# Output projection: the last two weight chunks' units in another order, the mean step without the root, cache copies at the attention heads' ends

## The chip, the cores and the metric

One core of one Trainium2 chip. The metric is device time in microseconds of one execution of the kernel. Before the change it is 959.69 us, the median of three runs (959.18 to 961.02). TensorE does matmuls, VectorE and ScalarE move and transform data, POOL (GpSimd) computes small things and issues some stores, SP issues most transfers.

## The reference

One inference step of a hybrid layer on 512 prompt tokens and 8 x 8 sample tokens, in float32. The input projection feeds two branches, dilated sliding-window attention (three groups of window and dilation, four heads) and retention (four heads). Both are gated, projected, merged and sent through one output projection and a LayerNorm:

```
out = (jax.nn.sigmoid(ga) * y_a + jax.nn.sigmoid(gb) * y_b) @ w_o
z = (DEEPNORM_ALPHA * x + out).astype(jnp.float32)
zm = jnp.mean(z, axis=-1, keepdims=True)
zv = jnp.mean(jnp.square(z - zm), axis=-1, keepdims=True)
y = ((z - zm) * lax.rsqrt(zv + EPS) * ln_g.astype(jnp.float32) + ln_b.astype(jnp.float32)).astype(x.dtype)
```

The outputs also hold the updated key/value caches: for each of 8 sample sequences and each window (128, 512, 2048 rows), the cache rows from DEC_T = 8 on move up by 8 and the new rows follow. The part that only moves is a copy from one DRAM tensor to another.

## The kernel before

**Matmuls.** Each float32 operand is split into a high part (xh, wh, uh) and a low part (xl, wl, ul), and three matmuls (high x high, high x low, low x high) are added up in a PSUM bank. Weights come in chunks of 1024 x 256. SP loads a chunk in two halves of 512 KB into `raw`; for each half ScalarE writes the high part to `wh` (L1235) and VectorE the low part to `wl` (L1478). There are two pairs wh/wl (chunks alternate) and only one raw, so SP loads a half of the next chunk (L391, L401) once VectorE has made the low part of the same half of the current chunk.

**Stages.** A: four attention heads (`stage_a` on SP, `attention_head` elsewhere), six weight chunks each. B: four retention heads over the caches. C: eight tiles of gates and branch projections. D: the output projection with the LayerNorm.

**Stage D.** w_o is taken in four chunks n = 0 to 3 of 256 columns. A unit (n, t) is the product for one chunk and one token tile: t = 0 to 3 are 128 prompt tokens with 24 matmuls, t = 4 are the 64 sample tokens with 16 matmuls, whose high and low rows are stacked in one operand. There are 20 units, v = 5n + t, chunk after chunk; unit v uses PSUM bank v % 8, and from v = 8 on waits until unit v - 7 and all before are evacuated (`ou_free`). For each unit VectorE computes z = ALPHA * z + bank (L1989, for t = 4 also L1993) and its statistics (L1996). With the last chunk it also aggregates the statistics to mean and variance (L1999), POOL makes 1/sqrt(var + EPS) in two steps (L729, L730), and VectorE, one tile later, does `normalise`: the mean step (z - mean) * ln_g (L1973), which waits for POOL's root, and the root step * rstd + ln_b (L1975). ScalarE's queue then stores the tile (L1465).

ScalarE makes the high part of chunk 1 when the branch products of stage C are done, that of chunk 2 after all five units of chunk 0, that of chunk 3 after all ten units of chunks 0 and 1, since those use the same wh.

**SP around stage D.** SP's queue is in order. Before stage D's end it issues: chunk 1; z (the input x again, 2.3 MB), ln_g and ln_b (512 KB each as they land); three copies for sequence 3 (2720, 672 and 160 KB); chunk 2; chunk 3; six more such copies. These nine copies are sequence b = 3 of the caches (b from `D_COPY_B` = 3 to `A_COPY_B` - 2 = 3):

```
for x in {1: (0,), 2: (), 3: (1, 2)}[n]:
    for b in range(D_COPY_B, A_COPY_B - 1):
        rows(2, b, x * 680, 680)
```

**SP in stage A.** At a head's end SP loads chunk 0 of the next head, and then issues six copies (504 and 120 KB for each of sequences 0 to 2). After the next chunk's load (chunk 1 of the next head) a copy of 2040 KB follows. POOL stores a head's new V rows at its end from a queue of its own; VectorE's first copy into kv of the next head (L1528) waits at L1579 for `kv_out`, which POOL gives when these stores have landed.

Of the kernel before, what the change touches and what calls it, by code (L numbers as in the profile page):

```python
# [25 lines left out]
ALU = mybir.AluOpType  # L26
# [3 lines left out]
P = 128  # L30
# [26 lines left out]
CW = 256  # L57
# [140 lines left out]
def bass_hybrid_step(nc, x_prompt, x_sample, cache128, cache512, cache2048, state_ret, w_in, w_pa, w_pb, w_o,  # L198
# [6 lines left out]
    with ExitStack() as ctx:  # L205
# [3 lines left out]
        def sem(name):  # L209
            return ctx.enter_context(nc.semaphore(name))  # L210
# [184 lines left out]
        def _(sp):  # L395
# [48 lines left out]
            def stage_a(h, last, first=False):  # L444
# [17 lines left out]
                else:  # L462
                    columns(h * A_CH + 6, (h * DH + (DH + OFF_K), h * DH + (DH + OFF_K + 512)), DH)
                for b in range(D_COPY_B):
                    rows(1, b, h * 126, 126)
                    rows(0, b, h * 30, 30)
# [130 lines left out]
            for n in range(1, 4):  # L597
                out_chunk(C0_O + n, n)
                if n == 1:
# [3 lines left out]
                    for dst, src in ((lng, ln_g), (lnb, ln_b)):  # L603
                        sp.dma_start(dst[:, :], src.rearrange("(a d) -> a d", a=1).to_broadcast([P, D_MODEL]))\
                            .then_inc(ln_in, 16)
                for x in {1: (0,), 2: (), 3: (1, 2)}[n]:
                    for b in range(D_COPY_B, A_COPY_B - 1):
                        rows(2, b, x * 680, 680)
                        rows(1, b, x * 168, 168)
                        rows(0, b, x * 40, 40)  # L610
            sp.wait_ge(copied, 16 * (H * 3 * D_COPY_B + RH * 4 + KT_N * 3 * (DEC_B - A_COPY_B) + 9 * (A_COPY_B - 1 - D_COPY_B)))


        @block.gpsimd
        def _(pool):
# [109 lines left out]
            own.after(pool.memset(zhf[:, :], -0.5))  # L725
            for t in range(TT):
                m = P if t < QBLK else NS
                pool.wait_ge(zvar_done, t + 1)
                own.after(pool.tensor_scalar(zrs[0:m, t:t + 1], zmv[0:m, t, 1:2], EPS, None, ALU.add))  # L729
                tt(zrs[0:m, t:t + 1], zrs[0:m, t:t + 1], zhf[0:m, t:t + 1], ALU.pow).then_inc(zrstd_done, 1)  # L730
# [3 lines left out]
        def _(pe):  # L734
# [493 lines left out]
        def _(act):  # L1228
# [241 lines left out]
        def _(dve):  # L1470
# [498 lines left out]

            def normalise(t):  # L1970
# [7 lines left out]
            for n in range(4):  # L1978
                if n < 3:
                    low(C0_O + n + 1, (n + 1) % 2)  # L1980
                if n == 0:
                    dve.wait_ge(z_in, 32)
                    dve.wait_ge(ln_in, 32)
                for t in range(TT):
                    v = n * TT + t
                    m = P if t < QBLK else NS
                    dve.wait_ge(ou_done, v + 1)
                    o = z[0:m, t, n * CW:(n + 1) * CW]
                    i = dve.scalar_tensor_tensor(out=o, in0=o, scalar=ALPHA, in1=bank[v % 8][0:m, 0:CW],  # L1989
                                                 op0=ALU.mult, op1=ALU.add)  # L1990
                    if t == QBLK:
                        own.after(i)
                        i = tt(o, bank[v % 8][NS:P, 0:CW], o, ALU.add)  # L1993
                    i.then_inc(ou_free, 1)
                    dve.wait_ge(ou_free, v + 1)
                    i = dve.bn_stats(zst[0:m, t, 6 * n:6 * n + 6], o)  # L1996
                    if n == 3:
                        own.after(i)
                        dve.bn_aggr(zmv[0:m, t, :], zst[0:m, t, :]).then_inc(zvar_done, 1)  # L1999
                        if t:  # L2000
                            normalise(t - 1)
# [28 lines left out]
```

## Time and profile before

| what | value |
|---|---|
| median of 3 runs | 959.69 us (959.18 to 961.02) |
| the profiled execution's own time | 964.06 us |
| its span, first to last instruction | 962.0 us |
| TensorE matmul busy | 927.8 us (96%) |
| VectorE busy | 561.2 us (58%) |
| ScalarE busy | 319.9 us (33%) |
| POOL busy | 205.5 us (21%) |
| moved by DMA | 219.86 MB, mean 229 GB/s |

In the rows PE is TensorE, PEld its weight loads, DVE VectorE, ACT ScalarE; a q behind a name (SPq) is the queue of that engine's sequencer. Times in the answers of the trace count from the span's start. The duration of a matmul in the rows includes its way through the array; matmuls overlap.

### The profile page before, as it was taken

What the parts mean: (1) busy time and instruction counts of PE and PEld (TensorE: products, weight loads), DVE (VectorE), ACT (ScalarE), POOL (GpSimd) and SP (SyncE); (2) the same over time, 40 slices, a digit from 0 to 9 for tenths busy, and PEclk for the clock granted to TensorE, in tenths of its full rate; (3) what the DMA queues carried; (4) which work ended last, traced back from release to release, by engine and by line L of the source; (5) the groups of instructions that cost most, each with busy time, mean ns of one, the idle gap of its engine ahead of it and who ended that gap; (6) DMA issues with size and microseconds to landing.
All of it is one profiled execution on the core that took longest, in us unless ns stands there. A gap on an engine that the chain in (4) does not pass through costs nothing.

```text
span 962.0 us, 19653 instructions
## 1 busy us (share of the span) xinstructions
PE 927.8 (96%) x7048; PEld 862.4 (90%) x7048; DVE 561.2 (58%) x1021; ACT 319.9 (33%) x505; POOL 205.5 (21%) x171
## 2 busy tenths in 40 slices
PE   7998999999999999999999999999989999999984
PEld 6997999999999999997887887887859999999984
DVE  4348634763386338656777786786785333333357
ACT  4123412440244024243443453442454232222110
POOL 0036102710271037151132124123110000000004
PEclk8999999999999999999999999999999999999988
DMA  7997589658964896262972783793687977777984
GB/s 208 209 282 276 191 161 279 219 180 167 278 225 165 168 279 229 81 243 99 310 263 105 254 309 122 251 324 113 218 313 246 294 258 257 246 263 266 325 296 171
DMA packets 162522, 219.86 MB, mean 229 GB/s; under 512 B 8336, under 2 KB 136080, under 8 KB 160656
## 3 DMA queue, kind: packets, MB, share of 16 engines
q1 hardware_dynamic: 157776, 205.90, 69.8%
q0 software_dynamic: 4048, 11.02, 3.6%
q10 hardware_dynamic: 656, 2.36, 0.7%
q8 instruction: 28, 0.46, 0.2%
q14 instruction: 14, 0.11, 0.0%
HBM read 206.53 MB, written 100.01 MB: 319 GB/s over the span
## 4 chain that ended last, share of the span: by engine, by line
PE 87%; DVE 5%; DMA 4%; issue 1%; ACT 1%; POOL 0%; POOLq 0%; SPq 0%; DVEq 0%; ACTq 0%
PE bank L742 20%; PE bank L744 19%; PE bank L743 19%; PE bank L737 6%; PE bank L1031 6%; PE bank L772 4%; PE bank L863 3%; PE bank L838 2%; DMA raw<-in_w_o_dram 2%; PE bank L1076 2%; PE bank L1067 1%; PE bank L992 1%; DVE part_l L1702 1%; DMA xn<-in_x_prompt_dram 1%; PE bank L1009 1%
## 5 line engine op out<-in xcount | busy, mean ns | idle before, releaser
L742 PE MATMUL bank<-xh,wh 128*128 128x288 f32 x640 | 192.2, 300 | 1.4 <-DVE vn L1540 1.3
L744 PE MATMUL bank<-xh,wl 128*128 128x288 f32 x640 | 188.6, 295 | 0.0
L743 PE MATMUL bank<-xl,wh 128*128 128x288 f32 x640 | 188.5, 294 | 0.0
L742 PE MATMUL bank<-wh,xh 128*128 128x256 f32 x640 | 186.3, 291 | 0.7 <-DVE qk L1668 0.6
L744 PE MATMUL bank<-wh,xl 128*128 128x256 f32 x640 | 181.7, 284 | 0.0
L743 PE MATMUL bank<-wl,xh 128*128 128x256 f32 x640 | 181.7, 284 | 0.0
L1478 DVE TENSOR_TENSOR wl<-raw,wh 128x1024 fp32r<-128x1024 f32 (+1 forms) x104 | 132.5, 1306 | 21.4 <-ACT wh L1235 20.3
L1235 ACT ACTIVATE wh<-raw 128x1024 fp32r<-128x1024 f32 (+1 forms) x104 | 102.2, 1019 | 83.1 <-PE bank L772 34.1
L742 PEld LDWEIGHTS bank<-wh,xh 128*128 128x128 f32 x640 | 123.4, 193 | 3.0 <-DVE qk L1668 0.8
L743 PEld LDWEIGHTS bank<-wl,xh 128*128 128x128 f32 x640 | 123.4, 193 | 1.1
L742 PEld LDWEIGHTS bank<-xh,wh 128*128 128x128 f32 x640 | 120.2, 188 | 3.9 <-issue 2.1
L744 PEld LDWEIGHTS bank<-wh,xl 128*128 128x128 f32 x640 | 123.3, 193 | 0.0
L743 PEld LDWEIGHTS bank<-xl,wh 128*128 128x128 f32 x640 | 120.2, 188 | 0.2
L744 PEld LDWEIGHTS bank<-xh,wl 128*128 128x128 f32 x640 | 120.1, 188 | 0.0
L645 POOL TENSOR_TENSOR far<-far,qrow 128x1024 f32<-128x1024 f32 x32 | 82.0, 2598 | 64.5 <-ACT qrow L1290 64.5
L1369 ACT ACTIVATE part_h<-cslot 128x512 fp32r<-128x512 f32 x104 | 60.1, 624 | 74.3 <-PE bank L1031 69.2
L1702 DVE TENSOR_TENSOR part_l<-cslot,part_h 128x512 fp32r<-128x512 f32 x104 | 68.0, 697 | 19.4 <-ACT part_h L1369 19.1
L1954 DVE TENSOR_TENSOR uc<-bank,sgc 128x288 f32<-128x288 f32 x32 | 14.5, 457 | 96.0 <-PE bank L744 94.6
L1528 DVE COPY kv<-bank 128x256 f32<-128x256 f32 x48 | 20.2, 422 | 57.8 <-PE bank L744 57.8
L632 POOL DMA_DIRECT2D out_dram<-kv x24 | 17.3, 720 | 141.4 <-DVE vn L1540 141.4
L1031 PE MATMUL bank<-part_h,pm 128*64 128x512 f32 x104 | 44.0, 423 | 2.7 <-DVE part_l L1702 2.7
L772 PE MATMUL bank<-wh,xh 128*128 128x256 f32 x160 | 39.7, 287 | 2.2 <-DVE kv L1528 2.2
(217 smaller groups left out, 1755.7 us busy)
## 6 DMA issues: line engine op xcount, KB each, us to landing
raw<-in_w_in_dram SPq DMA_DIRECT2D x128, 256.0 KB
cslot<-in_cache_kv_w_dram SPq DMA_DIRECT2D x32, 1024.0 KB, 6.1
out_dram<-in_cache_kv_w_dram SPq DMA_DIRECT2D x32, 1020.0 KB, 10.4
out_dram<-in_cache_kv_w_dram SPq DMA_DIRECT2D x12, 2040.0 KB, 10.0
far<-in_cache_kv_w_dram SPq DMA_DIRECT2D x32, 512.0 KB, 10.7
raw<-in_w_in_dram SPq DMA_DIRECT2D x16, 512.0 KB
out_dram<-in_cache_kv_w_dram SPq DMA_DIRECT2D x3, 2720.0 KB, 18.7
out_dram<-in_cache_kv_w_dram SPq DMA_DIRECT2D x16, 504.0 KB, 5.3
```

The source lines that it names most:

```text
L645: tt(a, a, qrow[:, :].rearrange("p (a e) -> p a e", a=1).to_broadcast([P, FAR_PIECE, DH]), ALU.mult).then_inc(far_prod, 1)
L737: return pe.transpose(out, in_, ident[0:k, 0:k])
L742: pe.matmul(out, lhs[0](k), rhs[0](k), start=(k == 0), stop=False)
L743: pe.matmul(out, lhs[0](k), rhs[1](k), start=False, stop=False)
L744: last = pe.matmul(out, lhs[1](k), rhs[0](k), start=False, stop=(k == n - 1))
L772: last = pe.matmul(out, pair[:, k, 0:P], part(k), start=(k == 0 and n == 0), stop=(k == KT_N - 1 and n == 1))
L863: last = pe.matmul(bank[2][:, 0:P], pt[bi % 2][:, x * P:(x + 1) * P], kv[:, k, (G + g) * DH:(G + g + 1) * DH], start=(x == 0), stop=(x == ...
L1031: last = pe.matmul(bank[4][0:BLK, :], probs, part[i % 3][0:n, :], start=(i == 0 and part is part_h), stop=(i == TILES and part is part_l))
L1235: act.activation(wh[par][:, s * HW:s * HW + n], wraw[s][:, 0:n], ACT.Copy).then_inc(w_high, 1)
L1369: act.activation(part_h[i % 3][:, :], cslot[s][:, k, :], ACT.Copy).then_inc(part_high, 1)
L1478: tt(wl[par][:, s * HW:s * HW + n], wraw[s][:, 0:n], wh[par][:, s * HW:s * HW + n].bitcast(F32), ALU.subtract).then_inc(w_low, 1)
L1702: tt(part_l[i % 3][:, :], src[:, :], part_h[i % 3][:, :].bitcast(F32), ALU.subtract)\
```

## The change

1. The ten units of chunks 2 and 3 are issued in an interleaved order, by a table `OUT_UNITS`: (2,0), (2,1), (3,0), (2,4), (3,1), (2,2), (3,4), (3,2), (2,3), (3,3). v is now the place in the table, so PSUM banks and waits follow it. Tiles finish in the order 0, 1, 4, 2, 3 (`FINISHED`), and POOL's roots and the stores go in that order.
2. `normalise` is split. The mean step (`centre`) follows a tile's aggregate and waits only for that (`zvar_done`); the root step waits for POOL and the mean step (`z_centred`), and is placed behind the statistics of the next unit.
3. The nine copies of sequence 3 leave stage D. At each attention head's end three more copies are issued (2040, 504 and 120 KB, 2.66 MB), the large one first.

```diff
+OUT_UNITS = ([(n, t) for n in range(2) for t in range(TT)]
+             + [(2, 0), (2, 1), (3, 0), (2, 4), (3, 1), (2, 2), (3, 4), (3, 2), (2, 3), (3, 3)])
+FINISHED = [t for n, t in OUT_UNITS if n == 3]
...
-                for b in range(D_COPY_B):
+                for b in range(D_COPY_B, A_COPY_B - 1):
+                    rows(2, b, h * 510, 510)
+                for b in range(A_COPY_B - 1):
                     rows(1, b, h * 126, 126)
                     rows(0, b, h * 30, 30)
...
-                for x in {1: (0,), 2: (), 3: (1, 2)}[n]:
-                    for b in range(D_COPY_B, A_COPY_B - 1):
-                        rows(2, b, x * 680, 680)
-                        rows(1, b, x * 168, 168)
-                        rows(0, b, x * 40, 40)
...
-            for t in range(TT):
+            for x, t in enumerate(FINISHED):
                 m = P if t < QBLK else NS
-                pool.wait_ge(zvar_done, t + 1)
+                pool.wait_ge(zvar_done, x + 1)
...
-            for n in range(4):
+            for v, (n, t) in enumerate(OUT_UNITS):
+                if v < 2:
+                    continue
                 chunk_ready(C0_O + n)
-                for t in range(2 if n == 0 else 0, TT):
-                    v = n * TT + t
-                    if v >= 8:
-                        pe.wait_ge(ou_free, v - 7)
-                    rows_of(bank[v % 8][:, 0:CW], uh, ul, t, n % 2).then_inc(ou_done, 1)
+                if v >= 8:
+                    pe.wait_ge(ou_free, v - 7)
+                rows_of(bank[v % 8][:, 0:CW], uh, ul, t, n % 2).then_inc(ou_done, 1)
...
+            def centre(x):
+                t = FINISHED[x]
                 m = P if t < QBLK else NS
-                dve.wait_ge(zrstd_done, t + 1)
-                own.after(dve.scalar_tensor_tensor(out=z[0:m, t, :], in0=z[0:m, t, :], scalar=zmv[0:m, t, 0:1],
-                                                   in1=lng[0:m, :], op0=ALU.subtract, op1=ALU.mult))
+                dve.scalar_tensor_tensor(out=z[0:m, t, :], in0=z[0:m, t, :], scalar=zmv[0:m, t, 0:1],
+                                         in1=lng[0:m, :], op0=ALU.subtract, op1=ALU.mult).then_inc(z_centred, 1)
+
+            def normalise(x):
+                t = FINISHED[x]
+                m = P if t < QBLK else NS
+                dve.wait_ge(zrstd_done, x + 1)
+                dve.wait_ge(z_centred, x + 1)
                 dve.scalar_tensor_tensor(out=z[0:m, t, :], in0=z[0:m, t, :], scalar=zrs[0:m, t:t + 1],
                                          in1=lnb[0:m, :], op0=ALU.mult, op1=ALU.add).then_inc(y_done, 1)
...
+                i = dve.bn_stats(zst[0:m, t, 6 * n:6 * n + 6], o)
+                if pending is not None:
+                    normalise(pending)
+                    pending = None
+                if n == 3:
+                    own.after(i)
+                    dve.bn_aggr(zmv[0:m, t, :], zst[0:m, t, :]).then_inc(zvar_done, 1)
+                    pending = FINISHED.index(t)
+                    dve.wait_ge(zvar_done, pending + 1)
+                    centre(pending)
+            normalise(pending)
```

VectorE, the end of the program, before: from (3,3)'s statistics through the last unit, (3,4).

```order
L1996 BN_STATS zst<-z 128x6 [waits ou_free]
L1999 BN_AGGR zmv<-zst 128x2 [waits dve_l]
L1973 SCALAR_TENSOR_TENSOR z<-z,zmv,lng 128x1024 [waits zrstd_done]
L1975 SCALAR_TENSOR_TENSOR z<-z,zrs,lnb 128x1024 [waits dve_l]
L1989 SCALAR_TENSOR_TENSOR z<-z,bank 64x256 [waits ou_done]
L1993 TENSOR_TENSOR z<-bank,z 64x256 [waits dve_l]
L1996 BN_STATS zst<-z 64x6 [waits ou_free]
L1999 BN_AGGR zmv<-zst 64x2 [waits dve_l]
L1973 SCALAR_TENSOR_TENSOR z<-z,zmv,lng 128x1024 [waits zrstd_done]
L1975 SCALAR_TENSOR_TENSOR z<-z,zrs,lnb 128x1024 [waits dve_l]
L1973 SCALAR_TENSOR_TENSOR z<-z,zmv,lng 64x1024 [waits zrstd_done]
L1975 SCALAR_TENSOR_TENSOR z<-z,zrs,lnb 64x1024 [waits dve_l]
```

The same place in the changed kernel: from (3,2)'s mean step through (2,3) and (3,3), the last units (lines of the changed kernel).

```order
L1974 SCALAR_TENSOR_TENSOR z<-z,zmv,lng 128x1024 [waits zvar_done]
L1995 SCALAR_TENSOR_TENSOR z<-z,bank 128x256 [waits ou_done]
L2002 BN_STATS zst<-z 128x6 [waits ou_free]
L1982 SCALAR_TENSOR_TENSOR z<-z,zrs,lnb 128x1024 [waits z_centred,zrstd_done]
L1995 SCALAR_TENSOR_TENSOR z<-z,bank 128x256 [waits ou_done]
L2002 BN_STATS zst<-z 128x6 [waits ou_free]
L2008 BN_AGGR zmv<-zst 128x2 [waits dve_l]
L1974 SCALAR_TENSOR_TENSOR z<-z,zmv,lng 128x1024 [waits zvar_done]
L1982 SCALAR_TENSOR_TENSOR z<-z,zrs,lnb 128x1024 [waits z_centred,zrstd_done]
```

Before, the last unit is followed by four 1024-wide steps, now by two, and the mean step no longer waits for `zrstd_done`.

SP, the end of the first attention head, before: the two half loads of the next head's first chunk (four transfers) and the copies.

```order
L401 DMA raw<-in_w_in_dram 128x4x128 [waits w_low]
L401 DMA raw<-in_w_in_dram 128x4x128
L431 DMA out_dram<-in_cache_kv_w_dram 16x8064
L431 DMA out_dram<-in_cache_kv_w_dram 16x1920
L431 DMA out_dram<-in_cache_kv_w_dram 16x8064
```

And now:

```order
L405 DMA raw<-in_w_in_dram 128x4x128 [waits w_low]
L405 DMA raw<-in_w_in_dram 128x4x128
L435 DMA out_dram<-in_cache_kv_w_dram 32x16320
L435 DMA out_dram<-in_cache_kv_w_dram 16x8064
L435 DMA out_dram<-in_cache_kv_w_dram 16x1920
```

A copy of 32 x 16320 numbers (2040 KB) stands between the loads and the smaller copies, of which there are eight now instead of six.

## Rows read from the trace of the kernel before

**Rows 1.** The page, part 4: the chain that ended last, by engine.

```profile
PE 87%; DVE 5%; DMA 4%; issue 1%; ACT 1%; POOL 0%; POOLq 0%; SPq 0%; DVEq 0%; ACTq 0%
```

**Rows 2.** Stretches: busy us by engine (x instructions), granted clock, DMA share, GB/s.

```profile
916.30:919.00 2.70, 0.01 (x1) 0.00 (x0) 2.45 (x2) 1.17 (x2) 0.00 (x0) 0.90 0.02 5
919.00:925.80 6.80, 6.76 (x33) 6.76 (x34) 6.20 (x13) 2.12 (x2) 0.00 (x0) 0.54 1.04 363
925.80:948.60 22.80, 22.45 (x193) 22.25 (x191) 13.69 (x27) 0.00 (x0) 6.23 (x6) 1.00 0.84 281
948.60:962.00 13.40, 0.00 (x0) 0.00 (x0) 9.27 (x12) 0.00 (x0) 5.41 (x4) 0.65 0.38 137
```

**Rows 3.** TensorE, timeline: start, us, operation [idle before <- releaser].

```profile
919.04 0.58 PE L742 MATMUL bank<-wh,uh 128*128 128x256 f32 x1 [2.73 <-DVE wl L1478]
...
947.98 0.27 PE L772 MATMUL bank<-wl,uh 128*128 128x256 f32 x1
```

**Rows 4.** ScalarE, timeline, stage D.

```profile
916.67 1.06 ACT L1235 ACTIVATE wh<-raw 128x1024 fp32r<-128x1024 f32 x1 [0.26 <-DMA raw<-in_w_o_dram]
```

**Rows 5.** SP queue, timeline, stage D.

```profile
892.80 1.81 SPq L431 DMA_DIRECT2D out_dram<-in_cache_kv_w_dram  x3
895.01 24.46 SPq L401 DMA_DIRECT2D raw<-in_w_o_dram  x4
```

**Rows 6.** The page, part 6: transfers, KB each, median us to landing.

```profile
cslot<-in_cache_kv_w_dram SPq DMA_DIRECT2D x32, 1024.0 KB, 6.1
...
out_dram<-in_cache_kv_w_dram SPq DMA_DIRECT2D x3, 2720.0 KB, 18.7
...
out_dram<-z ACTq DMA_DIRECT2D x4, 512.0 KB, 2.7
```

**Rows 7.** VectorE, timeline, stage D.

```profile
903.02 0.42 DVE L1989 SCALAR_TENSOR_TENSOR z<-z,bank 128x256 f32<-128x256 f32 x1 [6.96 <-DMA lnb<-in_ln_b_dram]
...
933.36 0.42 DVE L1989 SCALAR_TENSOR_TENSOR z<-z,bank 128x256 f32<-128x256 f32 x1 [1.92 <-PE bank L744]
...
935.23 0.41 DVE L1989 SCALAR_TENSOR_TENSOR z<-z,bank 64x256 f32<-64x256 f32 x1 [0.98 <-PE bank L772]
...
952.82 0.26 DVE L1999 BATCH_NORM_AGGREGATE zmv<-zst 64x2 f32<-64x24 f32 x1
...
954.24 1.28 DVE L1975 SCALAR_TENSOR_TENSOR z<-z,zrs,lnb 128x1024 f32<-128x1024 f32 x1
955.98 1.28 DVE L1973 SCALAR_TENSOR_TENSOR z<-z,zmv,lng 64x1024 f32<-64x1024 f32 x1 [0.46 <-POOL zrs L730]
957.29 1.28 DVE L1975 SCALAR_TENSOR_TENSOR z<-z,zrs,lnb 64x1024 f32<-64x1024 f32 x1
```

**Rows 8.** Stretches after the second attention head ends.

```profile
196.00:204.00 8.00, 8.00 (x70) 7.95 (x68) 6.53 (x13) 5.63 (x7) 0.21 (x1) 1.00 0.30 81
204.00:212.00 8.00, 8.00 (x66) 8.00 (x65) 5.03 (x8) 0.41 (x1) 0.10 (x1) 1.00 1.03 351
212.00:220.00 8.00, 8.00 (x68) 8.00 (x68) 2.63 (x6) 3.70 (x4) 0.43 (x1) 1.00 0.02 4
```

**Rows 9.** POOL, timeline, stage D.

```profile
939.38 0.23 POOL L729 TENSOR_SCALAR zrs<-zmv 128x1 f32<-128x1 f32 x1 [48.53 <-DVE zmv L1999]
939.69 0.57 POOL L730 TENSOR_TENSOR zrs<-zrs,zhf 128x1 f32<-128x1 f32 x1
...
953.16 1.12 POOL L729 TENSOR_SCALAR zrs<-zmv 64x1 f32<-64x1 f32 x1 [1.19 <-DVE zmv L1999]
954.37 1.58 POOL L730 TENSOR_TENSOR zrs<-zrs,zhf 64x1 f32<-64x1 f32 x1
```

**Rows 10.** SP, ScalarE, VectorE, timelines, where the third head begins.

```profile
204.43 0.58 SPq L431 DMA_DIRECT2D out_dram<-in_cache_kv_w_dram  x1
...
214.60 2.01 ACT L1235 ACTIVATE wh<-raw 128x1024 fp32r<-128x1024 f32 x2
...
216.12 0.42 DVE L1528 COPY kv<-bank 128x256 f32<-128x256 f32 x1 [1.14 <-PE bank L744]
```

More of the change, by code:

```diff
@@ L378, in bass_hybrid_step @@
         zvar_done, zrstd_done, y_done = sem("zvar_done"), sem("zrstd_done"), sem("y_done")
+        z_centred = sem("z_centred")
         y_stored, copied = sem("y_stored"), sem("copied")
@@ L605, in _ @@
                             .then_inc(ln_in, 16)
-                for x in {1: (0,), 2: (), 3: (1, 2)}[n]:
-                    for b in range(D_COPY_B, A_COPY_B - 1):
-                        rows(2, b, x * 680, 680)
-                        rows(1, b, x * 168, 168)
-                        rows(0, b, x * 40, 40)
-            sp.wait_ge(copied, 16 * (H * 3 * D_COPY_B + RH * 4 + KT_N * 3 * (DEC_B - A_COPY_B) + 9 * (A_COPY_B - 1 - D_COPY_B)))
+            sp.wait_ge(copied, 16 * (H * 3 * (A_COPY_B - 1) + RH * 4 + KT_N * 3 * (DEC_B - A_COPY_B)))
         @block.gpsimd
@@ L1459, in _ @@
             high(C0_O + 3, 1, lambda: act.wait_ge(ou_done, 2 * TT))
-            for t in range(TT):
+            for x, t in enumerate(FINISHED):
                 m = P if t < QBLK else NS
-                act.wait_ge(y_done, t + 1)
+                act.wait_ge(y_done, x + 1)
                 dst = y_prompt[0, t * P:(t + 1) * P, :] if t < QBLK else y_sample.rearrange("b t d -> (b t) d")
@@ L1967, in _ @@
             dve.sem_inc(ul_done, KT_N)
-            def normalise(t):
+            def centre(x):
+                t = FINISHED[x]
                 m = P if t < QBLK else NS
-                dve.wait_ge(zrstd_done, t + 1)
-                own.after(dve.scalar_tensor_tensor(out=z[0:m, t, :], in0=z[0:m, t, :], scalar=zmv[0:m, t, 0:1],
-                                                   in1=lng[0:m, :], op0=ALU.subtract, op1=ALU.mult))
+                dve.scalar_tensor_tensor(out=z[0:m, t, :], in0=z[0:m, t, :], scalar=zmv[0:m, t, 0:1],
+                                         in1=lng[0:m, :], op0=ALU.subtract, op1=ALU.mult).then_inc(z_centred, 1)
@@ L1975, in normalise @@
+            def normalise(x):
[3 more added lines that the diff above has]
+                dve.wait_ge(z_centred, x + 1)
                 dve.scalar_tensor_tensor(out=z[0:m, t, :], in0=z[0:m, t, :], scalar=zrs[0:m, t:t + 1],
                                          in1=lnb[0:m, :], op0=ALU.mult, op1=ALU.add).then_inc(y_done, 1)
[L1978 to L2001, printed above, removed]
@@ L2002, in _ @@
-            normalise(TT - 1)
+            low(C0_O + 1, 1)
+            dve.wait_ge(z_in, 32)
+            dve.wait_ge(ln_in, 32)
+            pending = None
+            for v, (n, t) in enumerate(OUT_UNITS):
+                if v in (TT, 2 * TT):
+                    low(C0_O + 1 + v // TT, (1 + v // TT) % 2)
+                m = P if t < QBLK else NS
+                dve.wait_ge(ou_done, v + 1)
+                o = z[0:m, t, n * CW:(n + 1) * CW]
+                i = dve.scalar_tensor_tensor(out=o, in0=o, scalar=ALPHA, in1=bank[v % 8][0:m, 0:CW],
+                                             op0=ALU.mult, op1=ALU.add)
+                if t == QBLK:
+                    own.after(i)
+                    i = tt(o, bank[v % 8][NS:P, 0:CW], o, ALU.add)
+                i.then_inc(ou_free, 1)
+                dve.wait_ge(ou_free, v + 1)
+                i = dve.bn_stats(zst[0:m, t, 6 * n:6 * n + 6], o)
+                if pending is not None:
+                    normalise(pending)
+                    pending = None
+                if n == 3:
+                    own.after(i)
+                    dve.bn_aggr(zmv[0:m, t, :], zst[0:m, t, :]).then_inc(zvar_done, 1)
+                    pending = FINISHED.index(t)
+                    dve.wait_ge(zvar_done, pending + 1)
+                    centre(pending)
```

## Prediction, made before the changed kernel ran

> **What bounds the kernel now.** I read the chain of waits first: the program ends on TensorE's chain for 87% of the span [rows 1], so only TensorE's gaps, its clock and what comes after its last matmul can give much. I then cut the end of the program into stretches [rows 2]. In the second of them TensorE is busy all the time at a mean granted clock of 0.54, that is at the lower of its two levels (1.2 of 2.4 GHz) nearly throughout; just before it stands a stretch of 2.7 us without a matmul, in which the clock was still mostly full, and after it the clock is 1.00. After its last matmul 13.4 us follow in which VectorE and POOL alone work.
>
> The gap of 2.73 us ended with VectorE's low half of chunk 2's weights [rows 3]. That waited for ScalarE's high half, which waited for the transfer of w_o, landed at 916.67 [rows 4]. The SP queue shows why it was late: it was issued at about 895 and 896 us, right behind three cache copies at 892.80 [rows 5], which carry 3.55 MB; such a copy took 18.7 us to land [rows 6]. What stands in front of those, z and the LayerNorm vectors, had landed at 903.02, since VectorE's first evacuation starts then, released by lnb [rows 7]. So the copies held the chunk back. The six copies of chunk 3's place come behind chunk 3's load and end before the last store; they cost nothing today.
>
> **The gap and the clock.** Without copies there, chunk 2 (1 MB) follows lnb. At the 351 GB/s of a stretch with loads and copies [rows 8] 1 MB takes 3.0 us, so it lands at about 906 to 907. ScalarE's two halves at 1.06 us are then done by 909, and VectorE's two lows of about 1.2 us start after the five evacuations from 903.02, four of 0.9 and one of 1.35 us: chunk 2 is ready by about 910.5, while TensorE needs it at 916.3. Freeing raw also lets SP issue chunk 3 at about 909 and 910. A 1 MB load has a median of 6.1 us to landing [rows 6]: about 916. The gap of 2.7 us goes, and with it, as the clock fell only after the gap, the half-speed stretch: 6.8 us at about half speed did 3.4 us of work. Together 6.1 us: the last matmul, now at 947.98 + 0.27 [rows 3], ends at 942.1.
>
> **What is late next: chunk 3.** The new order wants chunk 3 after two units of chunk 2 instead of after five. The stacked sample unit (t = 4, 16 matmuls) takes 1.87 us, by VectorE's starts behind TensorE at 933.36 and 935.23 [rows 7], so a unit of 24 matmuls takes 2.80. Two units put the need at 916.3 + 5.6 = 921.9. ScalarE may not touch wh1 before unit 9 ends (916.3), so its halves end at 917.4 and 918.4; VectorE evacuates unit 9 until 917.6 and makes the lows until about 920.1. That is 1.8 us of cover. Chunk 3 may land as late as about 919 before TensorE stops.
>
> **The end on VectorE.** Today the last sample tile is behind a pile: tile 3 is evacuated, then tile 2 normalised, and so on, and the last unit's aggregate starts only at 952.82 although TensorE ended at 948.2. After it come POOL's two steps, and only at 955.98 the mean step, at 957.29 the last step, done at 958.57 [rows 7, 9]. From TensorE's end that is 10.3 us.
>
> Now I add up the new order. TensorE's units end at: (3,0) 924.4, (2,4) 926.2, (3,1) 929.0, (2,2) 931.8, (3,4) 933.7, (3,2) 936.5, (2,3) 939.3, (3,3) 942.1. VectorE needs 0.9 us for a unit (z and statistics), 1.35 for a sample unit, 1.5 for aggregate and mean step (0.26 + 1.22 and the wait between), 1.25 to 1.28 for the root step [rows 7]. Finishing one tile costs VectorE 0.9 + 1.5 for its unit of chunk 3 and 0.9 + 1.25 for the next unit with the root step, 4.55 us, and TensorE needs 2.8 + 2.8 us for those two units, so no pile grows. In turn VectorE is done with: (3,0) and its mean step at 926.8; (2,4) and tile 0 at 929.4; (3,1) at 931.8; (2,2) and tile 1 at 934.0; (3,4) at 936.8; (3,2) with tile 4 and its own mean step at 940.5; (2,3) and tile 2 at 942.7; (3,3)'s statistics at 943.6 and mean step at 945.1.
>
> POOL is the unknown. Its two steps took 0.23 and 0.57 us while VectorE was idle, and 1.12 and 1.58 us beside VectorE's 1024-wide steps [rows 9]. The first ended at 954.28, just after VectorE had finished the mean step of tile 3 (its root step starts at 954.24), and the second at 955.95, 0.4 us after the end of that root step (954.24 + 1.28) [rows 7]. So I take it that POOL waits while such a step runs and is then quick: root ready 0.9 us after the mean step ends. The last root step then runs from 946.0 to 947.3; with some tenths for semaphores I take 947.6. If POOL needed its full 2.7 us each time, three waits would add up and the end is 949.8. If POOL did not wait at all, the root would be there when the mean step ends, and the end is 946.4.
>
> The Trainium skill ("SBUF — State Buffer", on reading its diagram of ports) says that VectorE and GpSimd share one pair of ports under an exclusive lock, which a VectorE operation with two SBUF inputs takes for its whole length against a GpSimd operation that reads SBUF. The trace agrees with that: the mean and root steps have z and lng or lnb as inputs, and POOL ended just behind them. By that rule the end is the 947.6 taken; without it the sum would be 1.2 us lower.
>
> The last store is now 512 KB of tile 3 instead of 256 KB of samples. Those of 512 KB have a median of 2.7 us to landing [rows 6]; today 3.4 us lie between VectorE's last step (958.57) and the end (962.0), issue included. I count nothing, within 0.3 us.
>
> **The copies at the heads' ends.** Each of four heads gets 2040 + 504 + 120 KB more, with three more issues of 0.58 us each on SP [rows 10]. At 351 GB/s the copies take 7.8 us. After a head's end the queues are at 0.30 for 8 us, and after the next load and copy at 0.02 for 8 us more [rows 8]: idle 5.6 + 7.8 = 13.4 us. So up to 2.2 us spill over the next chunk's loads, issued just ahead of the copy at 204.43. These have landed by about 206, since the 2.04 MB copy behind them (5.9 us of transfer) is over when the queues fall idle at 212 [rows 8, 10]; ScalarE takes them up only at 214.60, in a row that names no wait for a transfer [rows 10]. The cover is some 8 us against 2.2. I cost this at nothing; without that cover it would be the spill once a head. V's stores share the engines, and the next head's first copy into kv waits for them (`kv_out`); it starts at 216.12 [rows 10], and the copies end by about 205, so there are some 8 us here too. The 10.66 MB removed at the end are the same bytes.
>
> **Sum.** Last VectorE step 958.57 to 947.6: 11.0 us less, 6.1 of it TensorE's and 4.9 behind it. The profiled execution took 964.06 us, 2.1 more than its span and 4.4 more than the median of 959.69; it becomes 953.1. Against the median: **948.7 us**. Its own range: 947.3 to 951.3, from POOL's two bounds and 0.3 for the store.
>
> **Rivals.**
> - *Chunk 3 comes late.* TensorE stops after two units of chunk 2, as it stops today before chunk 2, and the clock falls behind it. For it: cover of only 1.8 us on VectorE, and my landing times are sums. Against: landing may be 3 us later than reckoned. A short gap plus 3.4 us gives 952.5 to 955.
> - *The mean step gains nothing, and POOL is the end.* POOL's steps in full, or VectorE piles up: only the gap, the clock and half the tail are gained. Against: the quick pair of POOL steps. 951.0.
> - *Slower: the heads' ends.* The copies push the weight loads past 214.6. TensorE then stops in every head, once or more, and each stop costs its length plus half of a stretch at the lower level (3.4 us of loss for 6.8 us at the end). From 8 us of extra lateness on it costs anything; to undo 11 us and 1.9 more (0.2%), each of four heads must lose 3.2 us or more, for instance by a stop of 1 us and 2.3 us of a low stretch: 948.7 + 4 x 3.3 = 961.9. Against: 13.4 us idle for 7.8. A milder form, one or two heads hit, gives 951 to 955.
> - *It does not do what it says:* a copy left in front of chunk 2. The order of SP shows none.
>
> **Chances.** Forecast 0.68; POOL's end 0.14; late chunk 3 0.08; heads hit mildly 0.05; slower 0.03; something that cancels it, within 0.2%, 0.02. Two tenths of a per cent (1.9 us) is about what a measurement of this kernel can tell from no change. All but the last two are faster by more: 0.95, 0.02, 0.03. The range, taking in the bounds of POOL and most of the two faster rivals, is 946.9 to 954.0.
>
> **What would show it.** Right: no TensorE gap near 916 and a granted clock of 1.00 until its last matmul at about 942; ScalarE's chunk-2 high halves at about 906 to 909; VectorE's last step about 5.5 us behind TensorE; unchanged starts of the heads. Wrong: a TensorE gap at the first unit of chunk 3 with 0.5 behind it, ScalarE released by a w_in transfer at the head starts, or POOL steps of 1.1 and 1.6 us after the last mean step has ended.

## The result, and the profile after

| | before | after |
|---|---|---|
| median of the first comparison | 960.36 us (4 runs) | 946.74 us (946.44 to 947.52, 4 runs) |
| ratio, 95% interval | | 0.9855 [0.9832, 0.9878] |
| profiled execution, own time | 964.06 us | 946.44 us |
| its span | 962.0 us | 944.4 us |

The changed kernel is faster by 13.6 us in this comparison. I had forecast 948.7 us, 11.0 less, with a range from 946.9: the direction and the mechanism came out, the time lies 0.16 us below the range. Two later comparisons gave the same time for the changed kernel and less for the gain (below).

The chain that ended last, by engine, of the changed kernel's page, reads nearly as before [rows 1]:

```profile
PE 88%; DVE 6%; issue 2%; DMA 2%; ACT 1%; POOL 1%; SPq 0%; POOLq 0%; DVEq 0%; ACTq 0%
```

Stretches of its stage D (columns as in [rows 2]): the end of chunk 1, the ten interleaved units, and what comes behind TensorE:

```profile
909.00:912.00 3.00, 3.00 (x28) 3.00 (x28) 1.93 (x5) 1.51 (x2) 0.00 (x0) 1.00 0.00 0
912.00:936.50 24.50, 24.50 (x211) 24.32 (x209) 20.76 (x34) 0.49 (x1) 7.45 (x8) 1.00 0.16 55
936.50:944.40 7.90, 0.02 (x1) 0.00 (x0) 3.92 (x6) 0.00 (x0) 1.88 (x2) 0.66 0.33 133
```

TensorE is busy throughout at a granted clock of 1.00; the gap and the stretch at 0.54 [rows 2] are gone. From the end of its last matmul to the end of the span there are 7.9 us, where there were 13.7 (948.25 to 962.0; the last stretch of [rows 2] starts a little later).

ScalarE's high halves of chunk 2 (the first two) and chunk 3, and SP's queue with the loads of w_o:

```profile
899.41 1.06 ACT L1236 ACTIVATE wh<-raw 128x1024 fp32r<-128x1024 f32 x1 [11.14 <-DMA raw<-in_w_o_dram]
900.72 1.06 ACT L1236 ACTIVATE wh<-raw 128x1024 fp32r<-128x1024 f32 x1 [0.26 <-DMA raw<-in_w_o_dram]
910.49 2.01 ACT L1236 ACTIVATE wh<-raw 128x1024 fp32r<-128x1024 f32 x2 [8.70 <-PE bank L773]
```

```profile
886.39 0.47 SPq L610 DMA_DIRECT2D lnb<-in_ln_b_dram  x1
889.08 16.12 SPq L405 DMA_DIRECT2D raw<-in_w_o_dram  x4
```

Chunk 2's second half was converted at 900.72, not at 916.67 [rows 4], with no copy ahead of it. Chunk 3's halves were released by TensorE's unit and not by a transfer, so the load was in time.

VectorE from lnb's landing to the end (compare [rows 7]), POOL's last root (compare [rows 9]) and TensorE's last matmul:

```profile
898.01 0.42 DVE L1995 SCALAR_TENSOR_TENSOR z<-z,bank 128x256 f32<-128x256 f32 x1 [7.88 <-DMA lnb<-in_ln_b_dram]
...
911.68 2.34 DVE L1479 TENSOR_TENSOR wl<-raw,wh 128x1024 fp32r<-128x1024 f32 x2
...
935.15 0.43 DVE L2002 BATCH_NORM_STATS2 zst<-z 128x6 f32<-128x256 f32 x1
935.54 1.29 DVE L1982 SCALAR_TENSOR_TENSOR z<-z,zrs,lnb 128x1024 f32<-128x1024 f32 x1
936.75 0.42 DVE L1995 SCALAR_TENSOR_TENSOR z<-z,bank 128x256 f32<-128x256 f32 x1
937.20 0.43 DVE L2002 BATCH_NORM_STATS2 zst<-z 128x6 f32<-128x256 f32 x1
937.66 0.26 DVE L2008 BATCH_NORM_AGGREGATE zmv<-zst 128x2 f32<-128x24 f32 x1
937.96 1.28 DVE L1974 SCALAR_TENSOR_TENSOR z<-z,zmv,lng 128x1024 f32<-128x1024 f32 x1
940.01 1.28 DVE L1982 SCALAR_TENSOR_TENSOR z<-z,zrs,lnb 128x1024 f32<-128x1024 f32 x1 [0.77 <-POOL zrs L731]
```

```profile
938.01 1.31 POOL L730 TENSOR_SCALAR zrs<-zmv 128x1 f32<-128x1 f32 x1 [2.50 <-DVE zmv L2008]
939.40 0.57 POOL L731 TENSOR_TENSOR zrs<-zrs,zhf 128x1 f32<-128x1 f32 x1
```

```profile
936.24 0.28 PE L745 MATMUL bank<-wh,ul 128*128 128x256 f32 x1
```

VectorE takes up the last unit at 936.75, as the last matmul ends (936.24 + 0.28), with no pile before it. POOL's first step, 0.23 us when VectorE is idle, lasts 1.31 us beside the mean step and ends with it (939.32 against 937.96 + 1.28 = 939.24); the second takes 0.57; VectorE waits 0.77 us for it.

### The profile page after: what moved, and what is told of

Its sections match the earlier page's. It is cut to its first block, busy times and chain, and to the rows that moved or that the text cites. A ratio compares the mean times of both kernels' runs of the same rounds, so it can differ in the third digit from the quotient of the medians.

```text
span 944.4 us, 19689 instructions
## 1 busy us (share of the span) xinstructions
PE 919.7 (97%) x7048; PEld 854.9 (91%) x7048; DVE 560.1 (59%) x1021; ACT 319.6 (34%) x505; POOL 203.6 (22%) x171
## 4 chain that ended last, share of the span: by engine, by line
PE 88%; DVE 6%; issue 2%; DMA 2%; ACT 1%; POOL 1%; SPq 0%; POOLq 0%; DVEq 0%; ACTq 0%
PE bank L743 20%; PE bank L744 20%; PE bank L745 20%; PE bank L738 5%; PE bank L1032 5%; PE bank L773 4%; PE bank L864 3%; PE bank L839 2%; PE bank L1077 2%; DVE part_l L1703 2%; PE bank L1068 2%; PE bank L993 1%; PE bank L1010 1%; DMA xn<-in_x_prompt_dram 1%; PE bank L1091 1%
## 5 line engine op out<-in xcount | busy, mean ns | idle before, releaser
L743 PE MATMUL bank<-wh,xh 128*128 128x256 f32 x640 | 186.0, 291 | 0.6 <-DVE qk L1669 0.6
L1479 DVE TENSOR_TENSOR wl<-raw,wh 128x1024 fp32r<-128x1024 f32 (+1 forms) x104 | 128.9, 1274 | 11.5 <-ACT wh L1236 10.7
L646 POOL TENSOR_TENSOR far<-far,qrow 128x1024 f32<-128x1024 f32 x32 | 84.0, 2658 | 63.6 <-ACT qrow L1291 63.6
L1703 DVE TENSOR_TENSOR part_l<-cslot,part_h 128x512 fp32r<-128x512 f32 x104 | 71.1, 727 | 18.4 <-ACT part_h L1370 17.9
L1032 PE MATMUL bank<-part_l,pm 128*64 128x512 f32 x104 | 41.0, 395 | 0.0
```

The costliest lines, as they stand in the source:

```text
L646: tt(a, a, qrow[:, :].rearrange("p (a e) -> p a e", a=1).to_broadcast([P, FAR_PIECE, DH]), ALU.mult).then_inc(far_prod, 1)
L743: pe.matmul(out, lhs[0](k), rhs[0](k), start=(k == 0), stop=False)
L1032: last = pe.matmul(bank[4][0:BLK, :], probs, part[i % 3][0:n, :], start=(i == 0 and part is part_h), stop=(i == TILES and part is part_l))
L1479: tt(wl[par][:, s * HW:s * HW + n], wraw[s][:, 0:n], wh[par][:, s * HW:s * HW + n].bitcast(F32), ALU.subtract).then_inc(w_low, 1)
L1703: tt(part_l[i % 3][:, :], src[:, :], part_h[i % 3][:, :].bitcast(F32), ALU.subtract)\
```

## The experiments

Times are medians, each beside runs of the kernel before on the same chip; e1 to e4 (before: 960.22 us), e5 to e8 (959.18) and e9 to e12 (957.56) ran together. The column "behind TensorE" is from the start of the last matmul to the end of VectorE's last step in the profile; the ratio is the comparison's own estimate and not the quotient of the two medians.

| run | what | us | ratio [95%] | behind TensorE |
|---|---|---|---|---|
| e1 | copies moved only | 954.73 | 0.9948 [0.9932, 0.9965] | 10.6 |
| e2 | order and split only | 954.19 | 0.9947 [0.9928, 0.9966] | 5.0 |
| e3 | sequence 3 not copied | 947.78 | 0.9886 [0.9866, 0.9906] | 5.0 |
| e4 | mean step behind the root | 952.12 | 0.9914 [0.9894, 0.9935] | 7.0 |
| e5 | changed kernel again | 946.72 | 0.9868 [0.9849, 0.9887] | 5.0 |
| e6 | plain order | 952.34 | 0.9926 [0.9910, 0.9942] | 9.4 |
| e7 | roots on ScalarE | 947.88 | 0.9887 [0.9865, 0.9908] | 5.4 |
| e8 | two sequences at heads' ends | 951.00 | 0.9911 [0.9892, 0.9930] | 5.0 |
| e9 | kernel before again | 957.88 | 1.0007 [0.9988, 1.0026] | 10.6 |
| e10 | copies behind chunk 3 | 950.39 | 0.9920 [0.9900, 0.9939] | 5.0 |
| e11 | last tile in halves | 947.70 | 0.9874 [0.9852, 0.9895] | 4.8 |
| e12 | changed kernel, third time | 946.77 | 0.9879 [0.9859, 0.9900] | 5.0 |

### e1, e2: one half of the change each

e1 is the kernel before with the diff's SP part alone, e2 the changed kernel with SP's part taken back.

```diff
-                for b in range(D_COPY_B):
+                for b in range(D_COPY_B, A_COPY_B - 1):
+                    rows(2, b, h * 510, 510)
+                for b in range(A_COPY_B - 1):
```

> The kernel before with only the nine copies of sequence 3 moved to the attention heads' ends. Theory 1 (the copies held chunk 2 of w_o back; the gap of 2.7 us and the half-speed stretch behind it go together): 6.1 us less than before, no TensorE gap in front of chunk 2, the granted clock 1.00 there, and the tail behind TensorE's last matmul as before (13.4 us). Theory 2 (the copies' move also speeds up the stages ahead of the output projection, as the 5.8 us that the changed kernel's profile is ahead at the first matmul of stage D would suggest): 10 to 12 us less. Rival: the copies cost something at the heads' ends: less than 6 us gained.

> The changed kernel with the nine copies back in stage D where they were. Theory 1: the gap before chunk 2 and the low clock stay (loss of 6.1 us against the changed kernel), the tail is the changed kernel's (7.8 us behind the last matmul instead of 13.7): some 6 us less than before. Rival: chunk 3, issued late behind chunk 2 and needed earlier by the new order, gives a second TensorE gap: only 1 to 4 us less than before.

e1: 5.5 us less than before; e2: 6.0 us less. Stretches of e1's stage D:

```profile
910.00:913.00 3.00, 3.00 (x28) 3.00 (x28) 1.69 (x4) 0.83 (x1) 0.00 (x0) 1.00 0.10 35
913.00:938.50 25.50, 25.20 (x217) 25.00 (x215) 15.93 (x29) 1.18 (x2) 6.24 (x6) 1.00 0.06 22
938.50:951.90 13.40, 0.00 (x0) 0.00 (x0) 9.32 (x12) 0.00 (x0) 5.41 (x4) 0.63 0.38 137
```

No gap, clock 1.00, and 13.7 us behind TensorE's last matmul (938.2) as before: theory 1. The stages ahead did not speed up in the median. Stretches of e2, with chunk 2 held back as before:

```profile
910.40:913.30 2.90, 0.11 (x1) 0.00 (x0) 2.45 (x2) 1.36 (x2) 0.00 (x0) 0.92 0.09 10
913.30:920.10 6.80, 6.75 (x46) 6.75 (x47) 6.57 (x13) 2.12 (x2) 0.00 (x0) 0.78 0.95 343
920.10:941.00 20.90, 20.90 (x180) 20.75 (x178) 18.61 (x33) 0.00 (x0) 7.45 (x8) 1.00 0.98 342
```

The gap is there (2.84 us), but the low clock behind it covers only part of the stretch (0.78 against 0.54). With what fell into the gap itself (0.92 and 0.90), the low clock lasted 3.4 us here and 6.8 us in [rows 2]. There was no second gap for chunk 3. The halves add up to 11.5 us of median.

### e9: the kernel before again

No edit.

> The kernel before once more, for a second profile. Theory 1 (the profile of before had 4 us of TensorE gaps at the first attention head's end that belong to that execution: two low halves of VectorE's took 8.7 us beside POOL's products, 3.4 to 4.7 us in all seven other profiles): those gaps are gone here and stage D begins 881 to 886 us after the first matmul instead of 887; the gap of 2.7 us before chunk 2 and the low clock behind it are there again. Rival (the gap belongs to the kernel before): it is there again, although the copies-only kernel, the same up to that point, did not have it.

TensorE's gap before chunk 2 and the stretch after it in this second profile:

```profile
915.00 0.39 PE L742 MATMUL bank<-wh,uh 128*128 128x256 f32 x1 [2.60 <-DVE wl L1478]
```

```profile
914.20:921.00 6.80, 6.00 (x51) 6.00 (x52) 6.40 (x14) 2.12 (x2) 0.00 (x0) 1.00 0.95 327
921.00:941.60 20.60, 20.41 (x175) 20.20 (x174) 13.99 (x27) 0.00 (x0) 6.23 (x6) 1.00 0.93 319
```

The gap is there at 2.60 us and the clock did not fall at all behind it: a miss, since I had expected the low clock again. So the same gap came with 6.8 us of low clock [rows 2], 3.4 us (e2) and none (here). From the end of chunk 1's last matmul to the end of the very last TensorE took 31.9, 30.5 and 29.0 us in these three, and 26.1 in the changed kernel: gap and clock together cost 5.8, 4.4 and 2.9 us, not 6.1.

The gaps at the first head's end are gone, as theory 1 had it. In the first profile they stood here, VectorE's two low halves and the TensorE gaps behind them:

```profile
80.11 8.72 DVE L1478 TENSOR_TENSOR wl<-raw,wh 128x1024 fp32r<-128x1024 f32 x2
...
90.35 0.39 PE L772 MATMUL bank<-wh,xh 128*128 128x256 f32 x1 [2.16 <-DVE kv L1528]
...
95.97 0.37 PE L742 MATMUL bank<-xh,wh 128*128 128x288 f32 x1 [1.29 <-DVE vn L1540]
```

and the same instructions in this profile and in the changed kernel's:

```profile
80.54 5.18 DVE L1478 TENSOR_TENSOR wl<-raw,wh 128x1024 fp32r<-128x1024 f32 x2
...
78.72 4.71 DVE L1479 TENSOR_TENSOR wl<-raw,wh 128x1024 fp32r<-128x1024 f32 x2
```

This is the same program as in the first profile, so the 3.5 us longer that they took, and the 3.5 us of TensorE gaps, belong to that execution. (I had put them at 3.4 to 4.7 us in seven other profiles; e1's took 5.8 and e7's 6.3.) Both times the lows ran beside POOL's products. That these kept VectorE waiting fits, but was not tried.

### e5 and e12: the changed kernel again

> The changed kernel once more, beside fresh runs of the kernel before. Theory 1 (the changes in stage D and behind it are worth 11.5 to 12 us; the rest of the 13.6 us first measured is the scatter of executions, whose granted clock falls for 3.4 us here and there in stages A and B): 947 to 949 us, 11.5 to 12.5 less than before, and a profile whose stages before stage D are within 3 us of the other kernels'. Theory 2 (the whole 13.6 us belong to the change): 946 to 947 again, 13.5 less.

> The changed kernel a third time, to compare the two kernels above with on the same chip. Both theories: 946 to 948.5 us, 12 to 13 us less than before; the scatter of single executions some 5 us wide.

946.72 and 946.77 us, 12.5 and 10.8 less than before. The changed kernel's median is steady; that of before moves between the comparisons (960.2, 959.2, 957.6). Over all 55 executions of before, e9's twelve among them, and 14 of the changed kernel the medians are 958.5 and 946.7: 11.8 us. In e5 the gain is theory 1's, the time theory 2's; for e12 I had expected 12 to 13 us less, and it was 10.8. The 13.6 us at first were in part scatter of the kernel before. In e9's profile against the changed kernel's, the last matmul is 4.9 us later (941.13 against 936.24), 2.0 of them before chunk 2 and 2.9 from there on, and 5.8 us more lie behind it (spans 955.1 and 944.4).

### e4 and e6: the split and the order, each undone

```diff
-                    dve.wait_ge(zvar_done, pending + 1)
-                    centre(pending)
```

(e4; the mean step goes into `normalise`, behind `zrstd_done`.)

```diff
-OUT_UNITS = ([(n, t) for n in range(2) for t in range(TT)]
-             + [(2, 0), (2, 1), (3, 0), (2, 4), (3, 1), (2, 2), (3, 4), (3, 2), (2, 3), (3, 3)])
+OUT_UNITS = [(n, t) for n in range(4) for t in range(TT)]
```

(e6.)

> The changed kernel with the mean step again behind POOL's root, both steps together behind the next unit's statistics; order of units and copies as in the changed kernel. POOL then works beside VectorE's short steps and is quick. After the last aggregate: 0.8 to 1.0 us of POOL, then 1.28 and 1.28 us, against 3.6 us in the changed kernel (0.3 to the mean step, 1.28, 0.77 of waiting, 1.28): theory 1 says that the split alone is worth less than 1 us, most of the tail's gain being the order; rival: the split is worth 2 us or more, since VectorE piles up without it.

> The changed kernel with units in the plain order (chunk 2's five, then chunk 3's five), the copies moved and the mean step split off. TensorE's end as in the changed kernel. VectorE: each unit of chunk 3 costs 0.9 + 1.25 + 1.55 = 3.7 us against TensorE's 2.8, so it piles up 0.9 us for each of four tiles, less what the short last unit takes, and ends 7.5 to 8 us behind TensorE, against 5.0 in the changed kernel: 2.5 to 3 us slower than the changed kernel. Rival (the order is worth little, since the split alone takes the root's wait away): within 1 us.

With e1 and the changed kernel they make a square of distances behind TensorE: neither 10.6, split alone 9.4, order alone 7.0, both 5.0. The order is worth 3.6 without and 4.4 with the split, the split 1.2 and 2.0. For e4 the rival came out (I had said under 1 us), for e6 I had the pile too small: 9.4 instead of 7.5 to 8. In the medians e6 is 5.6 us behind e5 on the same chip, where I had expected 2.5 to 3; 4.4 of them are this tail. The 8.1 us that e4 gained, against 12.5 of e5, are from different comparisons. In its own comparison it is behind e3 (the changed kernel without the copies of sequence 3, below) by 4.3 us in the medians and 2.7 by the ratios, 2.0 of them in the tail; the rest is open. Its profile has four short stretches of low clock before stage D, but so has e12's, which took 946.65 us.

POOL's last root in e4, and VectorE's steps from the tile before the last:

```profile
943.01 0.22 POOL L730 TENSOR_SCALAR zrs<-zmv 128x1 f32<-128x1 f32 x1 [3.82 <-DVE zmv L2004]
943.31 0.57 POOL L731 TENSOR_TENSOR zrs<-zrs,zhf 128x1 f32<-128x1 f32 x1
```

```profile
939.23 1.28 DVE L1975 SCALAR_TENSOR_TENSOR z<-z,zmv,lng 128x1024 f32<-128x1024 f32 x1 [0.25 <-POOL zrs L731]
940.55 1.28 DVE L1978 SCALAR_TENSOR_TENSOR z<-z,zrs,lnb 128x1024 f32<-128x1024 f32 x1
941.75 0.41 DVE L1991 SCALAR_TENSOR_TENSOR z<-z,bank 128x256 f32<-128x256 f32 x1
...
942.66 0.26 DVE L2004 BATCH_NORM_AGGREGATE zmv<-zst 128x2 f32<-128x24 f32 x1
943.91 1.28 DVE L1975 SCALAR_TENSOR_TENSOR z<-z,zmv,lng 128x1024 f32<-128x1024 f32 x1 [0.99 <-POOL zrs L731]
945.23 1.28 DVE L1978 SCALAR_TENSOR_TENSOR z<-z,zrs,lnb 128x1024 f32<-128x1024 f32 x1
```

With VectorE idle POOL needs 0.22 and 0.57 us. The reading that POOL is held while a 1024-wide step runs was right. From the last aggregate to the end e4 takes 3.85 us and the changed kernel 3.63, so on the last tile itself the split saves only 0.2: what it gains there by not waiting for the root it mostly loses again as POOL's first step is held beside the mean step. The other 1.7 us are a pile. In e4 the last unit is taken up at 941.75, 1.9 us after TensorE's end (939.53 + 0.28), because both wide steps of the tile before stand in front of it; in the changed kernel it is 0.2 us.

### e7 and e11: taking the root's wait away

```diff
+                    own.after(dve.tensor_scalar(zrs[0:m, t:t + 1], zmv[0:m, t, 1:2], EPS, None, ALU.add))
+                    dve.reciprocal(zhf[0:m, t:t + 1], zrs[0:m, t:t + 1]).then_inc(zinv_done, 1)
...
+                act.activation(zrs[0:m, t:t + 1], zhf[0:m, t:t + 1], ACT.Sqrt).then_inc(zrstd_done, 1)
```

(e7, all tiles; e11 has it for the last tile only.)

```diff
+            for e in range(2):
+                dve.scalar_tensor_tensor(out=z[:, t, e * 512:(e + 1) * 512], in0=z[:, t, e * 512:(e + 1) * 512],
+                                         scalar=zrs[:, t:t + 1], in1=lnb[:, e * 512:(e + 1) * 512],
+                                         op0=ALU.mult, op1=ALU.add).then_inc(y_done, 1)
```

(e11: the last root step, and a store behind each half.)

> The changed kernel with the root taken from POOL: VectorE adds EPS and takes the reciprocal (two short steps, 0.15 us each and a wait between), ScalarE takes the square root while VectorE does the mean step. Theory 1 (the 0.77 us that VectorE waits for POOL at the end come from POOL being held up by the mean step, which ScalarE is not): the wait goes, two steps of some 0.2 us come in front: VectorE's end 0.3 to 0.5 us nearer TensorE's last matmul, i.e. the same or up to 0.5 us faster. Rival: ScalarE's table load of 1.28 us or its issue falls on the last tile: 1 us slower.

> The changed kernel; for the last tile alone the root comes from ScalarE (VectorE adds EPS and takes the reciprocal, ScalarE the square root under the mean step, its table loaded before), and the root step and the store are made in two column halves. Theory 1: 0.43 us less from the last aggregate to the end of the root step as in the kernel with all roots on ScalarE, without the pile that its two extra steps per tile made there; and 0.3 to 0.6 us less behind it, since the last store is 256 KB: span behind TensorE's last matmul 0.6 to 1.0 us shorter than the changed kernel's. Rival: the two halves' fixed costs on VectorE and in the store eat it: within 0.2 us.

VectorE's end in e7:

```profile
940.17 0.41 DVE L1997 SCALAR_TENSOR_TENSOR z<-z,bank 128x256 f32<-128x256 f32 x1
940.62 0.43 DVE L2004 BATCH_NORM_STATS2 zst<-z 128x6 f32<-128x256 f32 x1
941.08 0.26 DVE L2010 BATCH_NORM_AGGREGATE zmv<-zst 128x2 f32<-128x24 f32 x1
941.38 0.15 DVE L2013 TENSOR_SCALAR zrs<-zmv 128x1 f32<-128x1 f32 x1
941.56 0.16 DVE L2014 RECIPROCAL zhf<-zrs 128x1 f32<-128x1 f32 x1
941.64 1.26 DVE L1976 SCALAR_TENSOR_TENSOR z<-z,zmv,lng 128x1024 f32<-128x1024 f32 x1
943.01 1.28 DVE L1984 SCALAR_TENSOR_TENSOR z<-z,zrs,lnb 128x1024 f32<-128x1024 f32 x1
```

The wait is gone: from the last aggregate to the end 3.2 us instead of 3.6. But the two short steps a tile made VectorE take up the last unit later, so it ended 5.4 us behind TensorE: a miss of the sum (0.3 to 0.5 us nearer was expected), with the mechanism as expected. e11 avoids that (4.8), and then loses it in the store: from VectorE's last step to the end of the span 3.7 us instead of 3.1. From the last matmul's end to the end of the span it has 8.1 us against 7.9, where 0.6 to 1.0 us less was expected. That is nearer to its rival. Neither is measurably different from the changed kernel: 947.88 against 946.72, 947.70 against 946.77.

### e3, e8, e10: where the copies go

```diff
-                for b in range(D_COPY_B, A_COPY_B - 1):
-                    rows(2, b, h * 510, 510)
-                for b in range(A_COPY_B - 1):
+                for b in range(D_COPY_B):
```

(e3: no copies of sequence 3 anywhere.)

```diff
-A_COPY_B = 5
-D_COPY_B = A_COPY_B - 2
+A_COPY_B = 6
+D_COPY_B = A_COPY_B - 3
```

(e8. By the same edit stage B copies sequence 5 instead of 4, and stage C has only two left.)

```diff
+                for x in {1: (), 2: (), 3: (0, 1, 2)}[n]:
+                    for b in range(D_COPY_B, A_COPY_B - 1):
+                        rows(2, b, x * 680, 680)
```

(e10: the nine copies behind chunk 3's load, none at the heads' ends.)

> The changed kernel without the copies of the three caches of sequence 3 altogether (36 transfers, 10.66 MB, left out; those output rows are not written). Theory 1 (the moved copies lie in idle time of the queues): same as the changed kernel within 1 us. Rival (they delay loads or stores at the heads' ends): 2 us or more faster than the changed kernel.

> The changed kernel with the copies of two sequences at every attention head's end instead of one: sequence 4 comes from stage B's place, sequence 5 from stage C's to stage B's (the same bytes in all). 15.6 us of copies instead of 7.8 stand in front of the next chunk's loads, with 5.6 us idle in front of those and 8 us of cover behind: they land about 10 us later than in the kernel before, 2 us past the point where ScalarE wants them. Theory 1 (the cover was 8 us): TensorE gaps of about 2 us at the start of each of three heads, each followed by a low clock: 5 to 12 us slower than the changed kernel. Rival (loads and copies share the queues evenly and the cover is larger): within 1 us of the changed kernel.

> The changed kernel with the nine copies neither ahead of chunk 2 nor at the heads' ends, but all behind chunk 3's load (10.66 MB, some 32 us at 335 GB/s, from about 905 us after the start). Theory 1: the gap before chunk 2 is gone as in the changed kernel; the copies end at about 938 to 941 us, beside the stores of the first tiles and before or at the last store: 0 to 2 us slower than the changed kernel. Rival (the copies outlast the stores, or z's stores wait behind them): 3 us or more slower.

e3 leaves the copies out, so its output is not complete. It is not faster than the changed kernel (947.78 against 946.7, ratio 0.9886 against 0.9855 to 0.9879). The moved copies cost nothing that can be seen in the times. In three of the eight profiles that have them (e1, e4, e6) TensorE has a gap of 0.7 to 1.2 us at the second or third head's end, in the five without none above 0.23 us; whether the copies cause it was not tried. In the changed kernel they fill the first of the three stretches behind a head's end that were partly idle in [rows 8], here 6 us earlier:

```profile
190.00:198.00 8.00, 8.00 (x69) 7.96 (x69) 7.03 (x13) 5.84 (x8) 0.80 (x2) 1.00 0.90 313
198.00:206.00 8.00, 8.00 (x67) 8.00 (x66) 5.12 (x10) 0.41 (x1) 0.00 (x0) 1.00 1.11 384
206.00:214.00 8.00, 8.00 (x69) 8.00 (x68) 2.04 (x6) 3.70 (x4) 0.54 (x1) 1.00 0.02 4
```

e8 found the edge. ScalarE's halves at the third head's start, and TensorE at the end of stage A:

```profile
209.95 1.28 ACT L1236 ACT_TABLE_LOAD   x1 [1.94 <-DMA raw<-in_w_in_dram]
...
407.81 0.58 PE L743 MATMUL bank<-wh,xh 128*128 128x256 f32 x1 [2.46 <-DVE qk L1669]
```

ScalarE did wait for the load, 1.94 us, just the 2 us forecast; TensorE had cover of its own and did not stop there, so the expected stops at three heads, 5 to 12 us in all, did not come. The stop came at stage A's end, 2.46 us where other profiles have 0.6, with a low clock behind it (the matmul took 0.58 us), and e8 is 4.3 us slower than e5. The stretch around it, between VectorE's low halves of stage B's first and fourth chunk (387 to 481 us), is 3.7 us longer than the same stretch of e5's profile; 1.3 us more are lost in stages B and C, whose copies e8 changes too. POOL issued its last store of stage A (L655) 13.4 us after the first of those low halves, in e5 and in the changed kernel's first profile 11.1 us after it, and the code has it wait for V's stores before that; that these were held up by the copies fits, but was not tried by itself.

e10 is 3.6 us slower than e12. Its transfers:

```profile
out_dram<-in_cache_kv_w_dram SPq DMA_DIRECT2D x3, 2720.0 KB, 21.6
...
out_dram<-z ACTq DMA_DIRECT2D x4, 512.0 KB, 11.0
```

The stores of z took 11.0 us to land instead of 2.6, beside copies that were still running. From VectorE's last step to the end of the span it has 5.4 us instead of 3.1. That is 2.3 of the 3.6 us. The clock in stage D is 1.00 as in the changed kernel, and the last matmul is 1.0 us later than in e12's profile and 0.1 us earlier than in e5's. I had expected 0 to 2 us; the rival came out. The copies could leave chunk 2's way without going to the heads' ends, but would then stand in the stores' way.

## Why the prediction was wrong by a little

The mechanism was right. What failed is the size of two numbers of the sum: the "4.9 behind it", the end on VectorE, which measured 5.9 us, and the 959.69 us that the sum was taken from, where 55 executions of the kernel before have a median of 958.5. The third, the 6.1 us of the gap, was too large, which hid part of the error.

- **Chunk 2 held back by the copies: right.** Without them it was ready at 904.7. Chunk 3's low halves ended at 914.0, 2.0 us before they were needed (1.8 reckoned). No gap in e1 or after.
- **"The gap ... and with it ... the half-speed stretch. Together 6.1 us": mis-sized, too large and too sure.** Three profiles have the gap at 2.6 to 2.8 us, with 6.8, 3.4 and 0 us of low clock: 5.8, 4.4 and 2.9 us. e1's median says 5.5. In the profile of before 0.6 of the 6.8 us fell into the gap, so the low clock cost 3.1 us of work and not 3.4. (My own units, eight of 2.8 and two of 1.87 us from 916.3 on, end at 942.4 and not 942.1.)
- **"The end on VectorE": mis-sized, 1.0 us too small.** I had VectorE's end 5.5 us behind the end of TensorE's last matmul, taking up the last unit 0.6 us late and the root 0.9 us behind the mean step, with 0.3 us for semaphores. It was 4.8: the unit taken up 0.2 us late, and the root ready 0.7 us behind. The store's 3.4 became 3.1 us. From the last matmul's end to the end of the span 13.75 us became 7.88: 5.9 less and not 4.9.
- **POOL held while VectorE's wide steps run: right.** POOL's first step ended with the mean step, and took 0.22 us without it (e4). The rule of the Trainium skill ("SBUF — State Buffer", reading the diagram) agrees with both rows.
- **Copies at the heads' ends at no cost: right** (e3), and the cover of 8 us for ScalarE's load to within tenths (e8).
- **"It becomes 953.1", for the profiled execution: 6.7 us too large.** It took 946.44. The two terms above make 0.7 of that. The rest is a term put at nothing: TensorE was through with chunk 1 at 910.4 instead of 916.3, 5.9 us earlier. This is not the change's: e1, with the copies moved, gained 5.5 us and not 10 to 12, and e9's profile of the kernel before is there at 912.4.
- **"Against the median: 948.7": the base and the range.** I subtracted from the median of three runs. Pooled, before is 958.5, 1.2 lower, and single executions of it spread from 956.1 to 963.6. With that base and a tail of 5.9 the sum is 946.8 at 5.8 for the gap, and 949.7 at 2.9; measured 946.7. So the 2.0 us between forecast and result are about the 1.0 us of the tail and the 1.2 us of the base. My range held POOL's bounds and the rivals, all upwards, and 1.8 us downwards, though the scatter of executions alone is wider than that.

What stays open: when the clock falls behind a gap of 2.7 us and when not; why e1 and e2 give 11.5 us together and the whole 10.8 to 13.6, which is within their intervals; and what makes the stages ahead of D differ between profiles: in the five whose kernels are the same up to there (before, e2, e3, e9, e10) the first low half of w_o ends anywhere from 876 to 885 us.

## What to carry to other kernels

Bulk copies that nobody waits for belong where the queues are measured idle, and not in front of the last loads in the same in-order queue: moving them was worth 5.5 us here. At a head's end, with some 13 us of idle queue, 7.8 us of copies cost nothing that can be seen, and twice as much cost 4.3 us. At a program's end, order the last units so that rows finish one after another and start each row's mean step before its root is known; the two are worth 5.6 us together, 3.6 to 4.4 of it by the order, and 1.7 of the 2.0 us of the split are a pile before the last unit that does not form. Price a TensorE gap from several profiles, since the clock's part of it can be all or nothing.

## What the runs showed of the hardware

- The same TensorE gap of 2.6 to 2.8 us came with 6.8, 3.4 or 0 us at the lower clock; in the first two it began 0.4 to 0.6 us before the gap ended.
- Small POOL steps on one column took 0.22 and 0.57 us with VectorE idle; beside a 1024-wide VectorE step with two SBUF inputs the one lasted until that step's end (1.31 us).
- Two VectorE low halves, 2.3 us together in stage D, took 8.7 us beside POOL's products in one execution of the kernel before and 5.2 in another.
- Stores of 512 KB took 11.0 us to land beside large DRAM copies and 2.6 alone, though they come from another queue.
